# One expert ahead: gate/up products before the down products of the expert in front, and rows kept in chunk order

**Profiler page.** How to read it: one execution, slowest core, us unless ns; L and a number is a source line. 1 busy time by engine, 2 the same in 40 slices (tenths; PEclk the granted TensorE clock), 3 DMA queues, 4 the chain that set the end, 5 groups by cost and what they waited for, 6 DMA issues and landing times.

```text
span 1310.6 us, 15190 instructions
## 1 busy us (share of the span) xinstructions
PE 1243.8 (95%) x6212; PEld 654.7 (50%) x6212; DVE 406.5 (31%) x817; ACT 246.4 (19%) x482; POOL 5.6 (0%) x25
## 2 busy tenths in 40 slices
PE   7999999999999999999999999999999999999996
PEld 6889877877953343343333334333333334333332
DVE  7742555546422121132112112221211122221113
ACT  6543454524500000010000000000000000000001
POOL 1000000000000000000000000000000000000000
PEclk9999899999988899999999999999999999999999
DMA  9645332225866999999999999999999999999992
GB/s 321 220 118 195 127 106 88 90 105 192 344 278 257 416 431 432 430 432 432 433 432 431 431 431 431 431 432 431 432 435 431 429 433 431 432 432 434 432 428 121
DMA packets 44137, 450.73 MB, mean 344 GB/s; under 512 B 9988, under 2 KB 11300, under 8 KB 30404
## 3 DMA queue, kind: packets, MB, share of 16 engines
q1 hardware_dynamic: 44068, 449.71, 82.4%
HBM read 448.64 MB, written 1.05 MB: 343 GB/s over the span
## 4 chain that ended last, share of the span: by engine, by line
PE 68%; DMA 29%; issue 1%; ACT 1%; DVE 1%; SPq 0%; DVEq 0%
PE ps L1878 22%; DMA ring<-in_w_gate_up 14%; DMA extra<-in_w_gate_up 13%; PE ps L1928 11%; PE ps L1446 5%; PE ps L1447 5%; PE ps L1448 5%; PE ps L1833 3%; PE ps L1796 3%; PE ps L1540 3%; DMA ring<-in_w_in 1%; PE ps L1671 1%; PE ps L1707 1%; PE ps L1904 1%; PE ps L1682 1%
## 5 line engine op out<-in xcount | busy, mean ns | idle before, releaser
L1327 DVE TENSOR_SCALAR early<-ps 128x512 f32<-128x512 f32 x32 | 22.1, 692 | 659.6 <-PE ps L1878 659.6
L1878 PE MATMUL ps<-ring,mT 128*64 128x512 f32 x768 | 178.0, 612 | 14.6 <-DMA ring<-in_w_gate_up 14.6
L1878 PE MATMUL ps<-ring,hT 128*64 128x512 f32 x768 | 176.5, 608 | 12.8 <-DMA ring<-in_w_gate_up 12.8
L1928 PE MATMUL ps<-ring,early 128*64 128x512 f32 x752 | 166.6, 595 | 0.0
L1878 PEld LDWEIGHTS ps<-ring,mT 128*64 128x64 f32 x768 | 60.1, 141 | 123.2 <-issue 121.5
L858 ACT ACTIVATE early<-early 128x512 f32<-128x512 f32 x32 | 20.2, 631 | 535.5 <-DVE early L1327 535.5
L1878 PEld LDWEIGHTS ps<-ring,hT 128*64 128x64 f32 x768 | 59.3, 140 | 119.8 <-issue 118.2
L1928 PEld LDWEIGHTS ps<-ring,early 128*64 128x64 f32 x752 | 52.1, 137 | 97.9 <-issue 97.9
L1446 PE MATMUL ps<-hT_high,ring_high 128*128 128x256 f32 x288 | 86.8, 301 | 1.2 <-PE ps L1448 0.9
L1302 DVE TENSOR_TENSOR xs<-ps,xs 128x1024 f32<-128x1024 f32 x64 | 78.0, 1219 | 30.3 <-PE ps L1833 30.3
L1447 PE MATMUL ps<-hT_low,ring_high 128*128 128x256 f32 x288 | 82.4, 286 | 0.0
(11 more groups left out here) (307 smaller groups left out, 1335.0 us busy)
## 6 DMA issues: line engine op xcount, KB each, us to landing
ring<-in_w_gate_up SPq DMA_DIRECT2D x46, 4096.0 KB, 28.4
ring<-in_w_down SPq DMA_DIRECT2D x18, 4096.0 KB, 30.1
extra<-in_w_gate_up SPq DMA_DIRECT2D x14, 4096.0 KB, 28.1
extra<-in_w_down SPq DMA_DIRECT2D x8, 4096.0 KB, 30.9
ring<-in_w_in SPq DMA_DIRECT2D x11, 2048.0 KB, 8.8
ring<-in_w_down SPq DMA_DIRECT2D x11, 2048.0 KB, 28.5
ring<-in_w_gate_up SPq DMA_DIRECT2D x4, 2048.0 KB, 11.8
extra<-in_w_gate_up SPq DMA_DIRECT2D x3, 2048.0 KB, 7.3
```

The source lines that it names most:

```text
L1327: v.tensor_scalar(gm.rearrange("p (k n) -> p k n", k=2), gu[:, :, :, 0], LIMIT, None, ALU.min).then_inc(g_clamped, 1)
L1878: i = mm(ps[half, k, :], x_of[:, c, :], w, start=c == 0, stop=c == KC - 1)
L1928: i = mm(ps[half, 5, :], lhs, w[:, 1024 * r + 512 * h:1024 * r + 512 * h + 512], start=s == 0 and r == 0, stop=s == 1 and r == 3)
```

**Starting point.**

| | before |
|---|---|
| time, median of 3 | 1305.17 us (1304.62 to 1314.6) |
| the profiled execution's own time | 1312.54 us |
| span of its profile | 1310.6 us |
| TensorE busy | 1243.8 us, 95% |
| VectorE busy | 406.5 us, 31% |
| ScalarE busy | 246.4 us, 19% |
| read from HBM | 448.64 MB |
| chain that ended last | PE 68%, DMA 29% |

**Reference program.**

```python
x = x + merged @ w_out[l]
x = x + moe_ffn(rms_norm(x, g_ffn[l]), w_router[l], b_router[l], w_gate_up[l],
                b_gate_up[l], w_down[l], b_down[l])
...
def expert_block(args):              # inside moe_ffn
    e, toks = args
    xt = h_pad[toks]
    gu = xt @ w_gate_up[e] + b_gate_up[e]
    g = jnp.minimum(gu[:, 0::2], SWIGLU_LIMIT)
    u = jnp.clip(gu[:, 1::2], -SWIGLU_LIMIT, SWIGLU_LIMIT)
    act = (u + 1.0) * g * jax.nn.sigmoid(SWIGLU_ALPHA * g)
    return act @ w_down[e] + b_down[e]
```

**Patch.**

- TensorE runs the gate/up products of expert n, then the transposes and down products of expert n-1; the scatter of expert n-2 sits between chunks of gate/up n (after c = 1 and c = 4), both halves of it in PSUM bank 6. VectorE and ScalarE follow that order.
- The weights are loaded in that order. For the experts 0 to 3 every load is a 2 MB half with a wait of its own; from expert 4 on they are 4 MB quads, and the last expert's down weights come in two halves after all else.
- ScalarE writes the normed rows with the columns in chunk order, so the gathers read them as contiguous columns. The idle matmuls ahead of the first gather (`keep_warm`) go from 3 to 1. The roundings of the bias table come earlier.

```diff
             sp.wait_ge(merged_ready, 2 * KC)
-            first_load(0, 5)
-            first_load(1, 0)
+            first_gate_up(1, 1)
+            first_gate_up(1, 2)
             sp.wait_ge(out_done, 4)
-            first_load(0, 2)
-            first_load(1, 1)
+            first_gate_up(0, 2)
+            first_gate_up(1, 3)
...
-            first_load(0, 4)
-            first_load(1, 2)
+            first_gate_up(1, 0)
+            first_down(1, 0)
             def item(level, q, j, later=0):
...
+                for i in range(2):
+                    sp.wait_ge(ring_used, before + BLOCKS * e + 2 * i)
+                    whole_load(e, i, 3 * j - 1 + i)
+                sp.wait_ge(ring_used, before + BLOCKS * e + 4)
+                whole_load(e - 1, 2, 3 * j + 1)
...
-            for s in (3, 4, 5):
-                sp.wait_ge(ring_used, s - 2)
-                first_load(1, s)
-            item(0, 0, 2, 1)
-            for j in range(3, 2 * GE):
+            sp.wait_ge(ring_used, 1)
+            first_down(1, 1)
+            for j in range(2, GE):
+                for s in range(KC // 2):
+                    sp.wait_ge(ring_used, gate_up_turn(j, s) - (SLOTS if (j, s) < (2, 2) else SLOTS - 1))
+                    first_gate_up(j, s)
+                for s in range(2):
+                    sp.wait_ge(ring_used, down_turn(j, s) - SLOTS + 1)
+                    first_down(j, s)
+            item(0, 0, GE, 1)
+            for j in range(GE + 1, 2 * GE):
                 item(0, 0, j)
...
+            last_down(0)
```

```diff
-                    a.activation(xn[:, b, cols], xs[:, b, cols], ACT.Copy, scale=stats[:, 2, 4 + b:5 + b]
-                                 ).then_inc(rows_scaled, 1)
+                    a.activation(xn[:, b, cols].rearrange("p (k m) -> p m k", k=4),
+                                 xs[:, b, cols].rearrange("p (m k) -> p m k", k=4),
+                                 ACT.Copy, scale=stats[:, 2, 4 + b:5 + b]).then_inc(rows_scaled, 1)
...
-            keep_warm(3)
-
-            xview = xn[:, :, :].rearrange("p b (s m k) -> p b s k m", m=P, k=4)
+            keep_warm(1)
...
-                        i = mm(ps[:, bank, GE * CAP * (c % 2):GE * CAP * (c % 2) + GE * CAP], xview[:, b, c // 4, c % 4, :], S[:, b, :],
+                        i = mm(ps[:, bank, GE * CAP * (c % 2):GE * CAP * (c % 2) + GE * CAP], xn[:, b, P * c:P * c + P], S[:, b, :],
...
                     if c % 2 == 1:
                         i.then_inc(ring_used, 1)
+                    if c == 1 and not (start and j < 2):
+                        t.wait_ge(out_copied, n - 1)
+                        t.wait_ge(st_copied, n - 1)
+                        if not (opening and j == 2):
+                            t.wait_ge(added, 2 * n - 4)
+                        scatter(0, 6, opening and j == 2)
+                    if c == 4 and not (start and j < 2):
+                        t.wait_ge(added, 2 * n - 3)
+                        scatter(1, 6, opening and j == 3)
...
+                gate_up(level, q, j)
+                if not (start and j == 0):
+                    act_transposed(n - 1)
...
+                if not (start and j == 0):
+                    selection_transposed(n - 1)
+                    t.wait_ge(actT_copied, n)
+                    for s in range(2):
+                        down(s, down_place(level, q, j, s))
```

More of the change, by code:

```diff
@@ L393, in arrival_of, with opens @@
[L393 to L408, removed]
+        def opens(level, q, j):
+            return isinstance(level, int) and isinstance(q, int) and level == q == 0 and j < GE
@@ new lines, in gate_up_turn, with down_turn, early_order, quad_arrival @@
+        def gate_up_turn(j, s):
+            return s if j == 0 else BLOCKS * j - 2 + s
+        def down_turn(j, s):
+            return BLOCKS * j + 2 + s
+        def early_order(turn):
+            return turn if turn < 3 else turn - 1
+        def in_spare(level, q, j, s):
+            return opens(level, q, j) and (j, s) == (0, 3)
+        def quad_arrival(level, q, quad):
+            return 2 * (quad % 4), 6 * (PAIRS * level + q) + quad // 4 + 1
+        def gate_up_place(level, q, j, s):
+            if opens(level, q, j):
+                order = early_order(gate_up_turn(j, s))
+                return place_of(order % SLOTS), order % SLOTS, order // SLOTS + 1
+            quad = s // 2 if isinstance(q, int) and q == j == 0 else 3 * j - 1 + s // 2
+            pos, turn = quad_arrival(level, q, quad)
+            return place_of(pos + s % 2), pos, turn
@@ new lines, in down_place, with last_down_place, gate_up_end @@
+        def down_place(level, q, j, s):
+            if opens(level, q, j):
+                order = early_order(down_turn(j, s))
+                return place_of(order % SLOTS), order % SLOTS, order // SLOTS + 1
+            pos, turn = quad_arrival(level, q, 3 * j + 1)
+            return place_of(pos + s), pos, turn
+        def last_down_place(level, s):
+            return place_of(6 + s), 6 + s, (24 * level + 24, level + 3)[s]
+        def gate_up_end(level, q, j):
+            done = 4 if isinstance(q, int) and q == j == 0 else BLOCKS * (2 * GE * q + j) + 2
+            return BLOCKS * NE * level + done
@@ L502, in half_load, with whole_load, first_gate_up, first_down @@
                 sp.dma_start(place_of(pos), src).then_inc(slot_full[pos], 16)
[L504 to L509, removed]
+            def whole_load(e, i, quad):
+                sp.dma_start(quads[quad % 4], rows_of_block(e, i)).then_inc(slot_full[2 * (quad % 4)], 16)
+            def first_gate_up(j, s):
+                half_load(j, s, early_order(gate_up_turn(j, s)) % SLOTS)
+            def first_down(j, s):
+                half_load(j - 1, KC // 2 + s, early_order(down_turn(j, s)) % SLOTS)
             sp.wait_ge(heads_done, len(closed))
             for s in (0, 1):
-                first_load(0, s)
+                first_gate_up(0, s)
             for part in range(3):
@@ L530, in _, with last_down @@
             sp.dma_start(spare[3], rows[:, 3, F:2 * F]).then_inc(spare_full, 16)
-            first_load(0, 4)
-            first_load(1, 2)
+            first_gate_up(1, 0)
+            first_down(1, 0)
             def item(level, q, j, later=0):
[L536 to L544, removed]
-            for s in (3, 4, 5):
-                sp.wait_ge(ring_used, s - 2)
-                first_load(1, s)
-            item(0, 0, 2, 1)
-            for j in range(3, 2 * GE):
+                e, before = 2 * GE * q + j, BLOCKS * NE * level - SLOTS + later
+                if isinstance(q, int) and q == j == 0:
+                    for i in range(2):
+                        sp.wait_ge(ring_used, before + 2 * i + 2)
+                        whole_load(0, i, i)
+                    return
+                for i in range(2):
+                    sp.wait_ge(ring_used, before + BLOCKS * e + 2 * i)
+                    whole_load(e, i, 3 * j - 1 + i)
+                sp.wait_ge(ring_used, before + BLOCKS * e + 4)
+                whole_load(e - 1, 2, 3 * j + 1)
+            def last_down(level):
+                for s in range(2):
+                    sp.wait_ge(ring_used, BLOCKS * NE * (level + 1) - SLOTS - 1 + s)
+                    half_load(NE - 1, KC // 2 + s, 6 + s)
+            sp.wait_ge(ring_used, 1)
[9 more added lines that the diff above has]
+            for j in range(GE + 1, 2 * GE):
                 item(0, 0, j)
@@ L558, in _ @@
                 with sp.Fori(1, LEVELS) as level:
-                    with sp.Fori(0, PAIRS) as q:
+                    for j in range(2 * GE):
+                        item(level, 0, j)
+                    with sp.Fori(1, PAIRS) as q:
                         for j in range(2 * GE):
                             item(level, q, j)
+                    last_down(level)
             for b in range(TB):
@@ L848, in _, with output_of, transposed, selection_transposed @@
                              ).then_inc(route_exp, 1)
-            def output_of(n):
-                a.wait_ge(ring_used, BLOCKS * n + BLOCKS)
+            def output_of(level, e):
+                a.wait_ge(ring_used, BLOCKS * NE * level + (BLOCKS * NE if isinstance(e, int) and e == NE - 1 else BLOCKS * e + 10))
                 a.activation(oE, ps[:, 5, :], ACT.Copy).then_inc(out_copied, 1)
[L853 to L858, removed]
+            def transposed(n):
                 a.wait_ge(actT_done, n + 1)
                 a.activation(actT, ps[:, 3, :], ACT.Copy).then_inc(actT_copied, 1)
+            def selection_transposed(n):
                 a.wait_ge(st_done, n + 1)
@@ L863, in item, with experts @@
                              ).then_inc(st_copied, 1)
+            def item(level, e):
+                n = NE * level + e
+                start = isinstance(e, int)
+                if not (start and e < 2):
+                    output_of(level, e - 2)
+                if not (start and e == 0):
+                    transposed(n - 1)
```

(159 more changed lines are left out.)

28 lines of the change are left out of this document (12 added, 16 removed).

**After the run.** Faster: a run takes 0.51% less time than it did.

| | before | after |
|---|---|---|
| time, median of 20 | 1305.97 us | 1299.93 us |
| range | 1303.3 to 1314.6 us | 1295.99 to 1303.6 us |
| ratio after / before | | 0.9949, 95% interval 0.9938 to 0.9961 |
| profiled execution: its own time, its span | 1312.54, 1310.6 us | 1300.69, 1298.8 us |

The change makes the kernel half a per cent faster: 6 us between the medians, where 17.5 us was forecast. The two profiles are 11.8 us apart: the profiled execution of before took 6.6 us more than the median of its kernel (the first experiment).

What follows compares the result with a forecast made beforehand. From about 440 us on the weight stream was taken to bound the kernel, leaving DMA idle time before it is full and the tail: 10 + 7.5 = 17.5 us off 1305.2; predicted 1287 us, range 1278 to 1298.

Steps and rivals of the forecast that it cites:

- the opening: Start of the experts, 380 to 440 us: halves refilled at once and the new order recover 10 of 19 us DMA idle.
- the tail: After the last weight byte: only two down products left for TensorE, 18.4 us in place of 25.9, gain 7.5 us.
- the earlier start: Before the experts: contiguous gathers and shorter warm-up start them perhaps 2 us earlier, counted inside the 10 us.
- the first of the two: Where quads begin again: expert 4's first load waits for the seventeenth block, near 442 us, leaving some 6 us idle.
- The way to slower: Gate/up: scatter halves sharing a PSUM bank cost TensorE 4 us per expert, 1322 us in all; chance of slower 0.06.

Runs made afterwards that it cites:

- the first experiment: The kernel before, unchanged, run again against the kernel before: 1306.24 us, ratio 1.0002 (0.9983 to 1.0021).

**Why the prediction missed.**

It said 1287 us (1278 to 1298), 17.5 us off the 1305.2 of before (which is 1287.7 and not the 1287.5 written; nothing hangs on it): 10 us from less DMA idle time in the opening of the experts, which it gave to the reordered loop and the 2 MB halves, and 7.5 us from a shorter tail behind the last weights. Measured were 1299.93 us against 1305.97, ratio 0.9949, 6 us. Two steps failed: the opening's gain was put down to the loop and the halves, which alone gained nothing, and the tail was mis-sized.

**The main cause of the gain is the rows in chunk order, which the prediction had put inside the opening's term as perhaps 2 us.** With the rows and one warm-up alone the kernel took 1300.69 us, ratio 0.9959 (0.9943 to 0.9974); with all three warm-ups kept, 0.9958; with the loop and the halves alone, 1306.67 us, ratio 1.0006 (0.9992 to 1.0019). The gathers take the rows as weights of TensorE, once with the columns four apart and once side by side. The weight loads of the first gather and TensorE's next groups, in the kernel before:

```profile
L1807 PEld LDWEIGHTS ps<-attn,xn x32: 309/329/329, 356.1 to 363.3; 128*128 128x128 f32 x32
```

```profile
356.27 7.51 PE L1807 MATMUL ps<-attn,xn 128*128 128x64 f32 x32
363.71 9.73 PE L1878 MATMUL ps<-extra,hT 128*64 128x512 f32 x32
```

and in the kernel after (min/median/max ns of one; then start us, us):

```profile
L1878 PEld LDWEIGHTS ps<-attn,xn x32: 186/192/192, 357.1 to 360.6; 128*128 128x128 f32 x32
```

```profile
357.06 3.83 PE L1878 MATMUL ps<-attn,xn 128*128 128x64 f32 x32
360.82 7.09 PE L1948 MATMUL ps<-extra,hT 128*64 128x512 f32 x32
```

A load takes 192 in place of 329 ns, the gather 3.8 in place of 7.5 us. The 32 gate/up matmuls behind it take 7.1 us, where they took 9.7 us in the profile of before and 8.6 us in a second profile of that kernel, run again unchanged, as the granted clock had fallen there (0.73 and 0.59 from 360 to 370 us in the first, 0.50 and 0.82 from 355 to 365 us in the second). So the first block is used 5.8 us sooner after the output product (13.5 against 19.3 us). DMA, which waits for used blocks in this stretch, restarts earlier, and in the profile with the rows alone its stream ended 4.9 us earlier than in the second profile of before, counted from the output product's end; the medians are 5.3 us apart (1306.02 and 1300.69). The Trainium skill says the same of such reads (SBUF — State Buffer, "Door 1: The DMA port swizzle"): SBUF has 16-byte cachelines and each access that crosses to a new one pays. Four float32 columns are 16 bytes, so every element here was on a new one, and the 329 against 192 ns agree. The same note lets 4 fp32 be strided for free; a step of just four was not free here.

**The step on the opening gave the gain to the wrong part of the change and took idle time for the only loss.** It read 19 us of DMA idle time, expected halves and the new order to give back 10, and counted the earlier start as perhaps 2 us within that. In the 120 us that begin 10 us after the output product's end DMA idled 19 us in the kernel before, run again, and 19 us with the loop and the halves alone; 14 and 12 us with the rows alone (one warm-up, three warm-ups); 10 us with the whole change. With the rows beside it, the new order closes the gap near 390 us, but it opens one near 435 us and one near 450 us, where the first 4 MB loads wait until 17 and 19 blocks are used. The prediction had seen the first of the two (6 us) and not the second; by itself the new order only moved the idle time. In the whole change idle time did fall by nearly the 10 us forecast, but the bytes didn't follow: in the same 120 us the kernel before, run again, moved 353 GB/s, the rows alone 372 (384 with three warm-ups) and the whole change 372. Against the 432 GB/s of the full stream that is an estimated 21.9, 16.7 (13.3) and 16.7 us of stream missing, so some 5 us were gained, and the rows alone gain as much. In the three profiles with the new order the missing stream is 6 to 7 us more than the idle time, in the five with the old order 1 to 3 us; why the busy engines move less in the new order is open. That the two new gaps hold the loop back is shown by the run in which expert 4's gate/up and expert 3's down weights come in halves too, each as soon as its place is free: 5 us of idle time, 392 GB/s and 1292.3 us, ratio 0.9897 (0.9869 to 0.9925), 7.6 us below the whole change.

**The number it took for the opening also held a low clock.** Its 19 us were two windows (380 to 400 and 420 to 440 us) of an execution of 1312.54 us, 6.6 us over the median, in which DMA idled 24 us in all; the gain was taken off the median. Run again, the same kernel took 1303.57 us at a granted clock of 0.984 and 1312.05 us at 0.972. In the profile read for the forecast the 32 matmuls above took 9.7 us and the two windows from 415 to 425 us had a clock of 0.69 and 0.63; in the second profile of before it was 8.6 us and 1.00. The stream's end moved by just the 10.0 us forecast between the two profiles (1284.7 to 1274.7), but that agreement is luck: counted from the output product's end it came at 934.7 us in the first profile of before and at 930.7 us in the second, so some 4 us of that gain belong to one long execution.

**The tail was mis-sized: 18.4 us forecast, 24.1 measured, gain 1.8 in place of 7.5 us.** The tail is the time from the end of the weight stream to the end of the span. The prediction put the last gate/up weights 19.5 us ahead of the stream's end and the end of the last down products 7.7 us behind it. The work behind the last gate/up landing was sized nearly right, 27.2 us to the end of the last down products (19.5 and 7.7) against 28.6. TensorE is what holds the end: those last products start at 1281.11 us, when the last weights have been there for 3 us. Wrong was where that landing lies: not 19.5 us ahead of the stream's end, the time of two down loads, but 15.2 us (1259.5 against 1274.7). The stream's end had been read from the mean share of the 16 DMA engines, and these don't end together, as the last windows of the kernel after show:

```profile
1270.00:1272.00 2.00, 2.00 (x12) 1.13 (x12) 1.97 (x4) 0.62 (x2) 0.00 (x0) 1.00 0.88 377
1272.00:1274.00 2.00, 2.00 (x12) 0.60 (x10) 0.38 (x2) 0.00 (x0) 0.00 (x0) 1.00 0.56 238
1274.00:1276.00 2.00, 2.00 (x12) 0.72 (x10) 0.00 (x0) 0.00 (x0) 0.00 (x0) 1.00 0.48 205
1276.00:1278.00 2.00, 2.00 (x11) 0.46 (x7) 0.00 (x0) 0.00 (x0) 0.00 (x0) 1.00 0.44 188
1278.00:1280.00 2.00, 1.98 (x12) 1.23 (x12) 0.08 (x1) 1.19 (x2) 0.00 (x0) 1.00 0.00 0
```

The mean share stays near a half until 1278 us, which reads as half of the engines done by 1272 to 1273 us and the others by 1278. If a load lands with its slowest engine, a landing comes later than the mean puts it; how much of the 4.3 us this makes wasn't separated. The profile of before had shown it already (from its chain: start us, us, what):

```profile
1247.53 32.37 DMA ring<-in_w_gate_up
1279.89 0.14 issue
```

Its last gate/up weights landed 4.8 us ahead of the stream's mean end (1279.9 against 1284.7), though 4 MB came behind them, 9.7 us at 431 GB/s, and its share was 0.83, 0.54, 0.55 and 0.37 in the four windows of 2 us from 1280 us. So what the prediction called the last byte's arrival was a mean over the engines, and the last byte came 3 to 4 us later. The Trainium skill has the engines finish independently (DMA: Bandwidth & Descriptors, "Why a DMA increments its semaphore by 16 and not by 1"), and the trace agrees. The new order trades nearly evenly: the last gate/up landing comes 10.4 us further ahead of the stream's end than before (15.2 against 4.8 us), and the work from it to the span's end grows by 8.6 us (39.3 against 30.7 us).

**What held.** Once it is full the stream runs at 431 to 432 GB/s in every kernel, so the cheaper gathers in the loop gain nothing there. The way to slower that the prediction feared, both scatter halves in one PSUM bank costing 4 us for each expert, didn't come: in the kernel after the down products of two experts start 26.2 us apart (460.94 and 487.17 us), against 26.5 before.

**What to carry to other kernels.**

Where a stream of weights bounds the time and waits for places at its opening, look for what delays the first use of a place: here a gather whose weight operand was read with a step of 16 bytes was worth more than a new order of the loop. When an order is changed to close a gap of the stream, follow the waits of the loads until the stream is full for good, as a gap that moves later costs as much; and count the bytes moved beside the busy share, as engines that show busy can move less. Before terms of one profile are taken off a median, hold the profiled execution's own time and clock against that median.

**What the runs showed of the hardware that was not expected.**

- The granted clock fell to 1.2 GHz for a part of the time behind the strided first gather in all three profiles that have it, and behind the contiguous one in none of the five that have that. In the kernel before, in two windows:

```profile
360.00:365.00 5.00, 5.00 (x21) 4.13 (x22) 1.54 (x6) 0.00 (x0) 0.00 (x0) 0.73 1.02 436
365.00:370.00 5.00, 5.00 (x16) 1.47 (x14) 1.88 (x7) 0.00 (x0) 0.00 (x0) 0.59 0.37 157
```

  TensorE was never idle there; before the fall it ran matmuls of 64 columns, each behind a weight load of 329 ns. The clock fell at later places of the opening too, with either gather (0.82 and 0.84 from 410 to 420 us in the kernel after), so this gather is not the only occasion.
- ScalarE pays for the step too, on the write: one of the four scalings of the rows (128x512) took 714 ns in the mean with both sides contiguous and 1163 ns written in chunk order. The first gather still began sooner.
- A busy DMA share doesn't mean full rate: from 380 to 400 us the kernel after shows 0.98 with 389 GB/s, where the full stream has 1.00 with 432. Why is open; halves of 2 MB are not enough for it, as loads of that size moved 425 and 433 GB/s in two windows (390 to 400 and 420 to 430 us) of the kernel with the old order of the loop and halves for experts 2 and 3.
